# Swapping two GpSimd products in a Mamba-2 chunk scan that runs under a TensorE projection

**Trace summary.** One profiled execution on the slowest core, in us unless ns is written; L12 is line 12 of the kernel. 1 busy time (PEld: TensorE's weight loads), 2 busy tenths in 40 slices (PEclk: granted clock), 3 DMA queues, 4 the chain that ended last, 5 costly groups with the idle time before them and its releaser, 6 DMA issues. The chain is left out here.

```text
span 3579.2 us, 57100 instructions
## 1 busy us (share of the span) xinstructions
PE 3348.0 (94%) x20476; PEld 3122.3 (87%) x20476; DVE 1544.5 (43%) x2735; ACT 1136.3 (32%) x2092; POOL 1212.6 (34%) x885
## 2 busy tenths in 40 slices
PE   5989989888899999999999999999769999999998
PEld 4659974676899999999899999998669999999998
DVE  4599982632321212122456777666611221212122
ACT  3512212442231212122345554544431321212122
POOL 2206842210322222212445555656533321222222
PEclk9979989986899999999999999999779999999998
DMA  3218654220311111111222222222141111111111
GB/s 126 55 30 137 192 182 119 60 76 14 84 53 47 44 48 43 47 47 57 85 70 87 93 93 93 79 90 61 67 173 59 42 47 47 47 47 47 47 45 68
DMA packets 343313, 263.80 MB, mean 74 GB/s; under 512 B 51958, under 2 KB 307974, under 8 KB 341606
## 3 DMA queue, kind: packets, MB, share of 16 engines
q1 hardware_dynamic: 327238, 232.18, 22.0%
q0 software_dynamic: 8192, 19.13, 1.6%
q10 hardware_dynamic: 7776, 11.09, 1.4%
HBM read 219.43 MB, written 44.76 MB: 74 GB/s over the span
## 5 line engine op out<-in xcount | busy, mean ns | idle before, releaser
L233 POOL TENSOR_TENSOR w_low_sb<-w_loaded_sb,w_high_sb 128x1024 fp32r<-128x1024 f32 (+1 forms) x278 | 567.5, 2048 | 1581.9 <-ACT w_high_sb L225 1564.1
L251 PE MATMUL psum<-act_high_sb,w_high_sb 128*128 128x344 f32 (+1 forms) x2544 | 817.4, 321 | 23.5 <-PEq L189 17.0
L251 PE MATMUL psum<-act_low_sb,w_high_sb 128*128 128x344 f32 (+1 forms) x2544 | 815.7, 321 | 0.0
L251 PE MATMUL psum<-act_high_sb,w_low_sb 128*128 128x344 f32 (+1 forms) x2544 | 815.6, 321 | 0.0
L251 PE MATMUL psum<-second_high_sb,w_high_sb 128*128 128x344 f32 x1728 | 553.3, 320 | 0.5 <-PEq L2259 0.5
L251 PE MATMUL psum<-second_low_sb,w_high_sb 128*128 128x344 f32 x1728 | 552.0, 319 | 0.0
L251 PE MATMUL psum<-second_high_sb,w_low_sb 128*128 128x344 f32 x1728 | 551.9, 319 | 0.0
L251 PEld LDWEIGHTS psum<-act_high_sb,w_high_sb 128*128 128x128 f32 (+1 forms) x2544 | 479.4, 188 | 24.8 <-issue 24.4
L251 PEld LDWEIGHTS psum<-act_high_sb,w_low_sb 128*128 128x128 f32 (+1 forms) x2544 | 479.7, 189 | 0.5
L251 PEld LDWEIGHTS psum<-act_low_sb,w_high_sb 128*128 128x128 f32 (+1 forms) x2544 | 479.3, 188 | 0.4
L225 ACT CAST w_high_sb<-w_loaded_sb 128x1024 fp32r<-128x1024 f32 (+1 forms) x230 | 239.6, 1043 | 556.2 <-PE psum L251 542.7
(11 more groups left out here) (426 smaller groups left out, 4728.4 us busy)
## 6 DMA issues: line engine op xcount, KB each, us to landing
w_loaded_sb<-in_w_up SPq DMA_DIRECT2D x64, 512.0 KB, 4.0
w_loaded_sb<-in_w_down SPq DMA_DIRECT2D x64, 512.0 KB, 3.7
w_loaded_sb<-in_w_in_odd SPq DMA_DIRECT2D x48, 512.0 KB, 3.9
key_pages_sb<-in_cache_k SPq DMA_DIRECT2D x64, 256.0 KB, 2.9
ecay_sum_spread_sb<-decay_sum_scratch SPq DMA_DIRECT2D x8, 2048.0 KB, 9.6
w_loaded_sb<-in_w_in_even SPq DMA_DIRECT2D x28, 512.0 KB, 4.0
x_sb<-x_scratch SPq DMA_DIRECT2D x2, 4128.0 KB, 15.0
gated_scratch<-gated_sb POOLq DMA_DIRECT2D x8, 1032.0 KB, 4.4
```

What stands on the lines that cost most here:

```text
L233: ins = self.nc.gpsimd.tensor_tensor(self.wl[:, par, k, 0:width], self.wf[:, par, k, 0:width], self.wh[:, par, k, 0:width].bitcast(F32), A ...
L251: ins = nc.tensor.matmul(out, w[:, par, k, 0:width], a[:, k, cols], start=n == 0, stop=n == 3 * KT - 1)
```

**Starting point.**

| | before |
|---|---|
| device time, median of 3 (lowest to highest) | 3577.98 us (3576.5 to 3580.77) |
| the profiled execution's own time / its span | 3580.77 us / 3579.2 us |
| TensorE busy (matmul) | 3348.0 us, 94% |
| VectorE, ScalarE, GpSimd busy | 43%, 32%, 34% |
| TensorE busy from 2315 to 2410 us, a stretch of the group loop | 90.94 of 95.00 us |

**Task.**

```python
def ssd_chunk(state, x, dt, bm, cm, a):
    acs = jnp.cumsum(dt * a, axis=1)
    seg = acs[:, :, None] - acs[:, None, :]
    lmat = jnp.exp(jnp.where(causal[None, :, :, None, None], seg, -jnp.inf))
    xdt = x * dt[..., None]
    cb = jnp.einsum('btgn,bsgn->btsg', cm, bm)
    y_diag = jnp.einsum('btsg,btsgh,bsghp->btghp', cb, lmat, xdt)
    y_off = jnp.einsum('btgn,bghpn->btghp', cm, state) * jnp.exp(acs)[..., None]
    dec_end = jnp.exp(acs[:, -1:] - acs)
    new_state = state * jnp.exp(acs[:, -1])[..., None, None] + jnp.einsum('bsgn,bsgh,bsghp->bghpn', bm, dec_end, xdt)
    return new_state, y_diag + y_off
# then, for all tokens: y + d_skip * x, times silu(z), an rmsnorm over each group, and the output projection
```

**Change tried.** GpSimd's `xdec` product moves behind the wait for `square_sums` and behind the `xd` product, and its `hold` (an increment of a counting semaphore) goes. ScalarE's wait before it overwrites the `rows` buffer names `x_decayed` instead of `x_d`, since `xdec` is now the later reader.

```diff
                         await_group(pool, S["rows_copied"], g, NBLK, n + 1)
 
-                        B.hold(pool)
-                        nc.gpsimd.tensor_tensor(xdec[:, n % 2, :].rearrange("p (h q) -> p h q", h=HPG),
-                                                rows[:, n % 2, 0:256].rearrange("p (h q) -> p h q", h=HPG),
-                                                head_cols(B.dend, g, n).unsqueeze(2).to_broadcast([P, HPG, PS]),
-                                                ALU.mult).then_inc(S["x_decayed"], 1)
                         await_group(pool, S["square_sums"], g, NBLK, max(n - 1, 0))
                         if n == 0:
                             pool.wait_ge(s_sout, g * 16)
...
                                                 B.dskip[:, bass.ds(g * HPG, HPG)].unsqueeze(2).to_broadcast([P, HPG, PS]),
                                                 ALU.mult).then_inc(S["x_d"], 1)
+                        nc.gpsimd.tensor_tensor(xdec[:, n % 2, :].rearrange("p (h q) -> p h q", h=HPG),
+                                                rows[:, n % 2, 0:256].rearrange("p (h q) -> p h q", h=HPG),
+                                                head_cols(B.dend, g, n).unsqueeze(2).to_broadcast([P, HPG, PS]),
+                                                ALU.mult).then_inc(S["x_decayed"], 1)
                         if n >= 1:
                             await_group(pool, S["state"], g, NBLK, n)
                             B.hold(pool)
...
                     if n >= 2:
                         await_group(act, S["chunk_state_sum"], g, NBLK, n - 1)
                         await_group(act, S["x_dt"], g, NBLK, n - 1)
-                        await_group(act, S["x_d"], g, NBLK, n - 1)
+                        await_group(act, S["x_decayed"], g, NBLK, n - 1)
                     nc.scalar.copy(rows[:, n % 2, :], B.psum[:, 3, 0:384]).then_inc(S["rows_copied"], 1)
```

**Effect.** The kernel now needs 0.68% more time.

| | before | after |
|---|---|---|
| device time, median | 3576.71 us | 3597.20 us |
| lowest to highest | 3575.60 to 3580.77 us | 3593.40 to 3599.88 us |
| ratio, 95% interval | | 1.0068 (1.0057 to 1.0080) |
| span of the profiled execution | 3579.2 us | 3597.6 us |

What follows compares the result with a forecast made beforehand. TensorE was taken to set the pace where the change acts, waiting once per group for `x_decayed`. Delay 13.6 us plus clock 2 us gave about 15.6 us more: 3593.5 us, 8 times in 10 between 3586 and 3602 us.

Steps and rivals of the forecast that it cites:

- Delay of 1.7 us a group: Chunk 4's `xdec` comes 1.7 us late where TensorE already waits; all lost, also in the last group: 8 x 1.7 = 13.6 us.
- Chunk 3's part: In chunk 3 GpSimd idles instead of making `xdec`, so its unbroken run to chunk 4 starts about 0.7 us later.
- The clock: Matmuls after chunk 4's longer wait take 2.94 instead of 1.88 us in about a third of groups newly: some 2 us.
- The way not to be slower: TensorE's 1.6 us wait per group for low weights absorbs the loss, leaving about 0.1 us a group: 3579 us.

**Why the prediction was right in cause and direction, and where a term was mis-sized.**

**The main cause.** TensorE sets the pace of the group loop. Once per group, in chunk 4 of the scan, it already waited 0.9 us for GpSimd's decay product, which its state sum needs. Making that product later made this wait longer (1.9 us in every loop group) and let TensorE's clock fall behind it. With the old order put back in chunks 3 and 4 alone the kernel took 3580.24 us, a ratio to before of 1.0005 (0.9995 to 1.0015), against 1.0068 for the full change: the other six chunks and ScalarE's changed wait hardly count.

**Delay of 1.7 us a group: nearly right as a sum.** The prediction let chunk 3 give 0.7 us (GpSimd no longer makes the product while it waits for ScalarE's square sums, so its busy run up to chunk 4 starts later) and chunk 4 1.0 us (the product comes second instead of first), both lost in full by TensorE, and took the same for the last group. In one loop group TensorE lost 0.48 us ahead of the turning of z (the transposes that begin its work on chunk 4), 1.01 us ahead of the state sum, and 0.15 us in chunk 7, which the prediction had at nothing: 1.64 us, or 11.5 us in the seven loop groups. Chunk 3's part was 0.5 us, not 0.7 us: of the 0.8 us by which GpSimd's run was put off, 0.3 us came back, as its product for the decayed state took 0.61 us there instead of 0.88 us. The last group grew by 2.7 us (80.84 to 83.55 us, store to store); with the wait filled with work it grew by 1.0 us (81.83 us), so an estimate from these is 1.0 us of delay and 1.7 us of clock. The delay is then 12.5 us, and the forecast was 13.6 us.

**The place of chunk 3's part: not as told.** The prediction put all of it into the wait for the decay product. With the old order put back in chunk 4 alone, that wait was 0.87 us, as before, and the 0.5 us stood ahead of the turning of z, which waits for VectorE's gated rows of the chunk before. VectorE had come late by a stretched instruction. Its product of x and dt, and GpSimd's four additions to the sample states, before and then after (timelines of both engines):

```profile
2067.44 0.92 DVE L3101 TENSOR_TENSOR x_dt_sb<-x_b_rows_sb,dt_rows_sb 128x256 f32<-128x256 f32 x1 [0.70 <-ACT x_b_rows_sb L3000]
...
2066.82 5.63 POOL L2806 TENSOR_TENSOR ample_ssm_state_sb<-ample_ssm_state_sb,conv_sum_sb 128x512 f32<-128x512 f32 x4
```

```profile
2071.51 1.41 DVE L3100 TENSOR_TENSOR x_dt_sb<-x_b_rows_sb,dt_rows_sb 128x256 f32<-128x256 f32 x1 [0.70 <-ACT x_b_rows_sb L2999]
...
2071.38 5.63 POOL L2805 TENSOR_TENSOR ample_ssm_state_sb<-ample_ssm_state_sb,conv_sum_sb 128x512 f32<-128x512 f32 x4
```

The four overlap by little; the first alone, from the same timelines, before and then after:

```profile
2066.82 1.26 POOL L2806 TENSOR_TENSOR ample_ssm_state_sb<-ample_ssm_state_sb,conv_sum_sb 128x512 f32<-128x512 f32 x1
```

```profile
2071.38 1.27 POOL L2805 TENSOR_TENSOR ample_ssm_state_sb<-ample_ssm_state_sb,conv_sum_sb 128x512 f32<-128x512 f32 x1
```

It ended at 2068.08 us before and at 2072.65 us after, and VectorE's product 0.28 us behind it in both. Since GpSimd's additions began 0.5 us later against VectorE's product, the product met nearly all of the first one and took 1.41 instead of 0.92 us. With the old order put back in chunk 3 alone it took 0.93 us. The Trainium skill, SBUF — State Buffer, section "Who interferes with whom", says that a VectorE instruction with two inputs in SBUF contends with a GpSimd instruction that reads SBUF, and that the ports they share are an exclusive lock; that the product ended 0.28 us behind the addition in both agrees with it.

VectorE's lateness moved the loss, but did not set its size. GpSimd's decay product of chunk 4 before, from the same timeline:

```profile
2075.06 0.79 POOL L2774 TENSOR_TENSOR x_decayed_sb<-x_b_rows_sb,decay_to_end_sb 128x256 f32<-128x256 f32 x1
```

It ended at 2075.85 us, and after at 2081.41 us (2080.35 + 1.06); the state sum began 0.05 us behind it in both (2075.90 and 2081.46 us). Counted from the last store of gated rows ahead of it (2032.88 and 2036.93 us) the product came 1.51 us later, 0.5 us of it because GpSimd's run began later and 1.0 us from the order in chunk 4, and TensorE lost 0.48 + 1.01 = 1.49 us. So GpSimd's delay was lost in full, as predicted. Without VectorE's stretch the 0.48 us would have stood in the wait for the product; that is worked out from these times and was not run.

**The clock: the mis-sized term.** The prediction gave it 2 us, for about a third of the groups running newly at half rate. The spread, the four matmuls behind the wait, ran at half rate in 7 of 7 loop groups, against 3 of 7 before: 4 more at 1.62 us each (measured in one of them, with the slower state sum in it), 6.5 us, and with the 1.7 us of the last group 8.2 us. The idle wait is the cause: filled with matmuls that do nothing else, while its end stayed, it left the spread at 1.88 us in all seven groups, and the kernel took 3588.56 us instead of 3597.20 us. The Trainium skill, TensorE: Matmul & The Clock Gate, section "What's actually happening", has the clock at 1.2 or 2.4 GHz by how busy the array has been of late; the granted clock of 0.52 behind the wait and of 1.00 behind the filled wait agree.

**The sum.** 12.5 + 8.2 = 20.7 us, and 20.5 us lie between the medians. That they agree so closely is luck: the counts come from one execution of each kernel, before from the slowest of its six, and 24 further executions of the changed kernel had a median of 3602.96 us. In the profiled executions the eight groups grew by 22.7 us (20.1 us from the first store of gated rows to the last, and 2.6 us in the first group). Of the 2 us that are left, at least 1.2 us are one group (104.16 us from store to store, where the other five of the loop took 102.56 to 102.95 us) in which the clock stayed low for longer; the rest was not taken apart. The forecast of 15.6 us on top was low by the clock's term, and the time of 3597.2 us lay within its range, 3586 to 3602 us; the median of the further executions is 1 us above it.

**The way not to be slower** was that TensorE's 1.6 us of waits for low weights would give the loss back. They stayed at 1.6 us in each loop group, so nothing was given back.

**Still open.** Why the half rate comes in only some groups at a wait of 0.87 us was not tried. Nor was it traced why the further executions of the changed kernel were some 5 us longer than the first six.

**What to carry to other kernels.**

Before reordering on an engine that looks idle two thirds of the time, look for the one place where the pacing engine already waits for it: there a product put in front of the awaited one counts in full (here 1.0 us a group), and so does a later start of the busy run that leads up to it (0.5 us); in the other chunks the new order cost 0.15 us a loop group. Where TensorE is the pacing engine, add to a longer wait what its clock takes behind it; here that was 1.6 us a time, about as much as TensorE's waits had grown (1.5 us). If such a wait can't be shortened, matmuls that are ready can be moved into it; here that was shown with matmuls that do nothing else, not with useful ones.

**What the runs showed of the hardware that was not expected.**

How surely the clock fell went with the wait: half rate behind 0.87 us of waiting came in 3 of 7 loop groups before, in 1 of 7 with the old order put back in chunks 3 and 4, and in 3 of 7 with it put back in chunk 4 alone; behind 1.9 us of waiting it came in 7 of 7, in the changed kernel and with the old order put back in chunk 3 alone. And a GpSimd instruction that started 0.5 us later against VectorE's cost VectorE that 0.5 us: the same product took 0.92 and 1.41 us by where it met the GpSimd addition.
